# An MLP up projection by seven block products instead of eight, with the output projection in two token passes and u kept in DRAM

### What is the reference?

```
h = rmsnorm(x, norm1_g) * (1 + scale1) + shift1
...                                      # projections, attention, Hyena convolution, gates -> merged
x = x + gate1 * (merged @ w_out)         # w_out 1024 x 1024
h2 = rmsnorm(x, norm2_g) * (1 + scale2) + shift2
u = square(relu(h2 @ w_up))              # w_up 1024 x 4096
x = x + gate2 * (u @ w_down)             # w_down 4096 x 1024
y = rmsnorm(x, final_g)
```

### What was edited?

The up projection takes its weights in 16 pairs of units (256 rows of u) and cuts each pair into four blocks of 128 x 512, and the tokens into two pairs of pieces (256 with 256 columns, 384 with 384), each cut in two halves of the channels. For each pair of units and each pair of pieces, seven block products (1 to 7) of half the depth replace the eight of the plain product. Three of the seven weight factors (`s1` to `s4` less one, made per pair of units on VectorE) and four of the token factors (`t1` to `t4`, made once on VectorE) are sums or differences of blocks; each factor is split into hi and lo. Products 1, 6, 7 and 4 are added up in one PSUM bank and copied out between them; the others are added to the copies on VectorE.

The up projection now runs whole before the down projection. u goes to a DRAM tensor as it is made; the down projection loads it group by group, splits it (hi on ScalarE, lo on GpSimd and VectorE) and keeps its former matmuls. The residual goes to DRAM after the output projection and returns for the down projection. The output projection goes over the tokens in two passes (first 640, then 640 columns, in pieces of 256 and 384), each loading and splitting all its weights. The semaphores are also cleared once more ahead of the stage before.

The diff, cut to its core:

```diff
 GEMM_BANKS = 4
 W_SLOTS = 4
 GT = 4
 GROUPS = FF // P // GT
-LATE = KD - 2
-OUT, UP, DOWN = range(3)
+
+
+def out_jobs():
+
+    jobs = [(n, n, c) for n in range(KD) for c in (0, 1)]
+    jobs += [(KD + n, n, c) for n in range(KD - 2) for c in (2, 3)]
+    jobs += [(KD + n, n, c) for c in (2, 3) for n in (KD - 2, KD - 1)]
+    return jobs
+
+
+def up_products():
+
+    begun = [(0, i, g) for i in (1, 2) for g in range(2)]
+    first = [(0, i, 0) for i in (5, 6, 3, 7, 4)]
+    early = [(1, 1, 0), (1, 2, 0)]
+    second = [(0, i, 1) for i in (5, 6, 3, 7, 4)]
+    rest = [(q, i, g) for q in range(1, PAIRS_UP) for i in (1, 2, 5, 6, 3, 7, 4) for g in range(2)]
+    order = begun + first + early + second + [x for x in rest if x not in early]
+    parts = [(0, i, 0) for i in (1, 2, 5, 6, 3, 7, 4)] + early + [(0, i, 1) for i in (1, 2, 5, 6, 3, 7, 4)]
+    return order, parts + order[len(parts):]
...
+    RECTIFIED = {job: n + 1 for n, job in enumerate(x for x in EMPTIED if x[1] == 4)}
+    MIXED = {job: n + 1 for n, job in enumerate(x for x in EMPTIED if x[1] in (2, 3, 7))}
+    GROUP_AT = {1: (0, 0), 2: (0, 1), 5: (1, 0), 6: (1, 1), 3: (2, 0), 7: (2, 1), 4: (3, 0)}
...
+        for p, (c, d) in enumerate(PARTS_OF):
+            w = QUADS[c][1]
+            size = 8 * HK * w
+            f["b11", p], f["b21", p] = (factor(f"{n}{p}", block_at[c] + i * size, w) for i, n in enumerate(("b11", "b21")))
+            f["b22", p], f["t1", p] = (factor(f"{n}{p}", block_at[d] + i * size, w) for i, n in enumerate(("b22", "t1")))
+            f["t2", p], f["t3", p] = (factor(f"{n}{p}", t_at + i * size, w) for i, n in enumerate(("t2", "t3")))
+            t_at += 2 * size
+            f["t4", p] = [x[:, HK:KD, QUADS[q][0]:QUADS[q][0] + w] for x, q in ((xr, d), (xr, c), (x1, c))]
+        FACTOR = {1: "b11", 2: "b21", 5: "t1", 6: "t2", 3: "b22", 7: "t3", 4: "t4"}
...
+        g_lo.append(st.over("glo3", g3_at + 4 * HK * P, [P, 1, HK, P], F32R))
+        tmp = x1[:, 0:2]
+        u_out = x1[:, 2:4]
+        u_raw, u_hi, u_lo = ([st.over(f"{n}{s}", at[s], [P, GT, T], dt) for s in range(2)] for n, at, dt in (
...
+        up_bank = {1: bank[0:2], 6: bank[0:2], 7: bank[0:2], 4: bank[0:2], 2: bank[2:4], 5: bank[4:6], 3: bank[4:6]}
+        down_bank = bank[2:6]
...
+            def store_u(job):
+
+                q, i, p = job
+                r = int(i == 4)
+                sp.wait_ge(made, MIXED[q, 7 if r else 3, p])
+                if r:
+                    sp.wait_ge(squared, RECTIFIED[job])
+                cols = quad(p)
+                dst = g.u[2 * q + r].rearrange("p (h t) -> p h t", h=2)[:, :, cols]
+                src = u_out[:, r].rearrange("p (h t) -> p h t", h=2)[:, :, cols]
+                sp.dma_start(dst, src).then_inc(u_stored[r][p], 16)
+
+            def load_u(group):
+
+                s = group % 2
+                if group >= 2:
+                    sp.wait_ge(u_l, 2 * group - 2)
+                    sp.wait_ge(u_l2, 2 * group - 2)
+                for k in range(GT):
+                    u = GT * group + k
+                    for p in range(2):
+                        sp.wait_ge(u_stored[u % 2][p], 16 * (u // 2 + 1))
+                    sp.dma_start(u_raw[s][:, k], g.u[u]).then_inc(u_in[s], 16)
 
...
+            def empty(job):
+                q, i, p = job
+                if i in (2, 3, 7):
+                    return
+                w = QUADS[PARTS_OF[p][0]][1]
+                act.wait_ge(up_mm, UP_AT[job] + 1)
+                src = up_bank[i][p][:, 0:w]
+                if i == 4:
+                    if q:
+                        act.wait_ge(u_stored[1][p], 16 * q)
+                    out = u_out[:, 1, up_cols(job)]
+                    act.activation(out, src, ACT.Relu).then_inc(rectified, 1)
+                    act.wait_ge(rectified, RECTIFIED[job])
+                    act.activation(out, out, ACT.Square).then_inc(squared, 1)
+                    return
+                if i == 1 and q == 0:
+                    act.wait_ge(t_made, 4 * p + 3)
+                elif i == 6:
+                    act.wait_ge(mixed, MIXED[q, 2, p])
+                elif q:
+                    act.wait_ge(mixed, MIXED[q - 1, 3 if i == 1 else 7, p])
+                act.activation(tmp[:, int(i == 5), quad(p)], src, ACT.Copy).then_inc(copied, 1)
...
+            def split_u(group):
+                s = group % 2
+                if group == 1:
+                    act.wait_ge(up_mm, len(UPS))
+                elif group >= 2:
+                    act.wait_ge(down_mm, LAST_DOWN[GT * (group - 1) - 1] + 1)
+                act.wait_ge(u_in[s], 16 * GT * (group // 2 + 1))
+                for k in range(GT):
+                    act.activation(u_hi[s][:, k], u_raw[s][:, k], ACT.Copy).then_inc(u_h, 1)
...
+            def up(job):
+                q, i, p = job
+                w = QUADS[PARTS_OF[p][0]][1]
+                s, at = GROUP_AT[i]
+                pe.wait_ge(gl_done, 4 * q + s + 1)
+                if q == 0:
+                    if i in (1, 2):
+                        pe.wait_ge(first_l, 2 * p + i)
+                    else:
+                        pe.wait_ge(low[FACTOR[i]], p + 1)
+                if i == 1:
+                    if q:
+                        pe.wait_ge(rectified, RECTIFIED[q - 1, 4, p])
+                    else:
+                        pe.wait_ge(added, len(OUTS) - 1 + p)
+                elif i == 2 and q:
+                    pe.wait_ge(mixed, MIXED[q - 1, 2, p])
+                elif i == 5 and q:
+                    pe.wait_ge(mixed, MIXED[q - 1, 3, p])
+                elif i == 6:
+                    pe.wait_ge(copied, COPIED[q, 1, p])
+                elif i == 3:
+                    pe.wait_ge(copied, COPIED[q, 5, p])
+                elif i == 7:
+                    pe.wait_ge(copied, COPIED[q, 6, p])
+                elif i == 4:
+                    pe.wait_ge(mixed, MIXED[q, 7, p])
+                hi, lo, _ = f[FACTOR[i], p]
+                for k in range(HK):
+                    mm_ = products(pe, up_bank[i][p][:, 0:w], g_hi[s][:, at, k], g_lo[s][:, at, k], hi[:, k], lo[:, k],
+                                  i in (1, 2, 5) and k == 0, i in (4, 2, 3) and k == HK - 1, True)
+                mm_.then_inc(up_mm, 1)
...
+            def tokens(name, p):
+                c, d = PARTS_OF[p]
+                top, bottom = x1[:, 0:HK], x1[:, HK:KD]
+                t1, t2 = f["t1", p][2], f["t2", p][2]
+                if name == "t1":
+                    dve.wait_ge(shifted, d * KD + HK)
+                    ins = dve.tensor_tensor(t1, top[:, :, quad(d)], top[:, :, quad(c)], ALU.subtract)
+                elif name == "t3":
+                    ins = dve.tensor_tensor(f["t3", p][2], bottom[:, :, quad(d)], top[:, :, quad(d)], ALU.subtract)
+                elif name == "t2":
+                    dve.wait_ge(shifted, d * KD + KD)
+                    dve.wait_ge(t_made, 4 * p + 1)
+                    ins = dve.tensor_tensor(t2, bottom[:, :, quad(d)], t1, ALU.subtract)
+                else:
+                    dve.wait_ge(t_made, 4 * p + 2)
+                    dve.wait_ge(first_l, 2 * p + 2)
+                    ins = dve.tensor_tensor(bottom[:, :, quad(c)], bottom[:, :, quad(c)], t2, ALU.subtract)
+                ins.then_inc(t_made, 1)
...
+            def weight_sums(q):
+                if q >= PAIRS_UP:
+                    return
+                for s in range(2):
+                    dve.wait_ge(*landed(N_OUT + 2 * q + s))
+                if q:
+                    dve.wait_ge(gl_done, 4 * q - 1)
+                else:
+                    dve.wait_ge(mm, LAST_OUT[N_OUT - W_SLOTS] + 1)
+                a11, a12 = raw[0][:, 0:HK], raw[0][:, HK:]
+                a21, a22 = raw[1][:, 0:HK], raw[1][:, HK:]
+                s1, s2, s4, s3 = (sums_w[:, i] for i in range(4))
+                dve.tensor_tensor(s1, a21, a22, ALU.add).then_inc(sums_made, 1)
+                dve.wait_ge(sums_made, 4 * q + 1)
+                dve.tensor_tensor(s2, s1, a11, ALU.subtract).then_inc(sums_made, 1)
+                dve.wait_ge(sums_made, 4 * q + 2)
+                dve.tensor_tensor(s4, a12, s2, ALU.subtract).then_inc(sums_made, 1)
+                dve.tensor_tensor(s3, a11, a21, ALU.subtract).then_inc(sums_made, 1)
...
+            def empty(job):
+                q, i, p = job
+                if i in (1, 5, 6, 4):
+                    return
+                w = QUADS[PARTS_OF[p][0]][1]
+                r = int(i == 7)
+                out = u_out[:, r, up_cols(job)]
+                dve.wait_ge(up_mm, UP_AT[job] + 1)
+                dve.wait_ge(copied, COPIED[q, {2: 1, 3: 6, 7: 5}[i], p])
+                if q and i in (2, 7):
+                    dve.wait_ge(u_stored[r][p], 16 * q)
+                dve.tensor_tensor(out, up_bank[i][p][:, 0:w], tmp[:, r, quad(p)], ALU.add).then_inc(mixed, 1)
+                dve.wait_ge(mixed, MIXED[job])
```

(306 more changed lines are left out.)

650 lines of the change are left out of this document (399 added, 251 removed).

### What did one profiled run look like?

The page is one execution under the profiler, slowest core; times in us unless marked ns, Lnnn a source line. Parts: engine busy times, 40 slices in busy tenths (PEclk is TensorE's granted clock), DMA queues, the critical chain, the costliest instruction groups (busy, mean ns, idle before and its releaser), DMA issues. The chain is left out here.

```text
span 2738.7 us, 35942 instructions
## 1 busy us (share of the span) xinstructions
PE 2623.9 (96%) x14658; PEld 2241.8 (82%) x14658; DVE 1272.0 (46%) x1851; ACT 901.1 (33%) x1528; POOL 796.4 (29%) x504
## 2 busy tenths in 40 slices
PE   6779999899999999999999799999999999999998
PEld 3568888788888898888887688888888888888887
DVE  8878765365655445444886611444121221212216
ACT  5342221155555445544311611323112122121121
POOL 2449982001101110100344232204223233232230
PEclk9889999999999999999999999999999999999999
DMA  8777765512313231310878321401111110111102
GB/s 281 248 264 231 238 217 197 197 57 94 107 50 116 97 113 41 116 71 39 297 236 281 142 93 58 146 16 54 39 39 35 36 46 31 43 36 38 39 31 77
DMA packets 101690, 314.21 MB, mean 115 GB/s; under 512 B 12181, under 2 KB 29687, under 8 KB 101142
## 3 DMA queue, kind: packets, MB, share of 16 engines
q1 hardware_dynamic: 81558, 241.64, 25.6%
q0 software_dynamic: 19968, 70.26, 7.8%
HBM read 232.70 MB, written 70.78 MB: 111 GB/s over the span
## 5 line engine op out<-in xcount | busy, mean ns | idle before, releaser
L2677 DVE SCALAR_TENSOR_TENSOR tl_x<-tl_b,all_mod,tl_x 128x512 f32<-128x512 f32 (+1 forms) x216 | 142.7, 662 | 351.5 <-PE tl_b L90 348.5
L88 PE MATMUL at_out<-h_hi,hd_nexthi 128*128 128x424 f32 (+1 forms) x672 | 264.8, 394 | 6.4 <-PEq L80 3.5
L88 PE MATMUL tl_b<-tl_hi,tl_whi 128*128 128x512 f32 (+1 forms) x720 | 255.5, 355 | 2.4 <-ACT tl_r L2512 2.4
L89 PE MATMUL tl_b<-tl_lo,tl_whi 128*128 128x512 f32 (+1 forms) x720 | 255.0, 354 | 0.0
L90 PE MATMUL tl_b<-tl_hi,tl_wlo 128*128 128x512 f32 (+1 forms) x720 | 254.7, 354 | 0.0
L723 DVE TENSOR_REDUCE at_nmax<-at_s 128x1 f32<-128x1280 f32 (+1 forms) x160 | 196.9, 1273 | 105.0 <-PE at_s L592 104.2
L541 POOL TENSOR_TENSOR hd_nextlo<-at_raw,hd_nexthi 128x1024 fp32r<-128x1024 f32 x26 | 61.4, 2361 | 629.6 <-ACT hd_nexthi L641 629.6
L89 PE MATMUL at_out<-h_lo,hd_nexthi 128*128 128x424 f32 (+1 forms) x672 | 239.9, 357 | 0.0
L90 PE MATMUL at_out<-h_hi,hd_nextlo 128*128 128x424 f32 (+1 forms) x672 | 239.7, 357 | 0.0
L2767 DVE TENSOR_TENSOR tl_r<-tl_r 128x512 f32<-128x512 f32 (+1 forms) x96 | 65.7, 686 | 356.3 <-ACT tl_r L2512 356.3
L676 ACT ACTIVATE at_e<-at_s,at_nmax 128x1280 f32<-128x1280 f32 (+1 forms) x160 | 185.3, 1159 | 135.7 <-DVE at_nmax L723 135.7
(11 more groups left out here) (336 smaller groups left out, 6224.8 us busy)
## 6 DMA issues: line engine op xcount, KB each, us to landing
hy_tab<-in_hy_tab POOLq DMA_DIRECT2D x68, 512.0 KB, 6.0
mg_nextraw<-in_w_tail SPq DMA_DIRECT2D x36, 512.0 KB, 3.5
tl_raw<-in_w_tail SPq DMA_DIRECT2D x36, 512.0 KB, 3.6
hd_wa<-in_w_adaT SPq DMA_DIRECT2D x32, 512.0 KB, 4.4
at_raw<-in_w_proj SPq DMA_DIRECT2D x26, 512.0 KB
s_gatesT<-at_pad SPq DMA_DIRECT2D x16, 640.0 KB, 2.9
mg_gate<-s_gatesT SPq DMA_DIRECT2D x16, 640.0 KB, 5.1
s_spec<-fd_ob SPq DMA_DIRECT2D x38, 256.0 KB, 4.4
```

Source lines behind the costliest of these rows:

```text
L88: pe.matmul(out, w_hi, x_hi, start=first, stop=False)
L89: pe.matmul(out, w_hi, x_lo, start=False, stop=False)
L2677: dve.scalar_tensor_tensor(out=x1[:, n, at:at + m], in0=bank[x % GEMM_BANKS][:, 0:m], scalar=g.mod[:, gate, SEG_OF[c]:SEG_OF[c] + 1], in1= ...
```

### How long did it take before?

| | |
|---|---|
| time, median of 3 runs | 2742.16 us (2737.09 to 2744.59) |
| span of the profiled execution | 2738.7 us |
| TensorE matmuls (PE) | 2623.9 us busy, 96% of the span, 14658 matmuls |
| TensorE weight loads (PEld) | 2241.8 us, 82% |
| VectorE (DVE) | 1272.0 us, 46% |
| ScalarE (ACT) | 901.1 us, 33% |
| GpSimd (POOL) | 796.4 us, 29% |
| mean DMA | 115 GB/s |

### What did the forecast say?

TensorE was taken to bound the kernel where the change acts. Sum: 2742 - 47 (up projection) + 2 (output projection) + 18 (waits at two seams) = 2715 us, range 2698 to 2742; faster 0.76, same 0.12, slower 0.12.

### Faster or slower?

Slower: a run takes 0.75% more time than it did.

| | before | after |
|---|---|---|
| time, median | 2741.65 us (2737.09 to 2744.59) | 2761.43 us (2756.79 to 2764.15) |
| span of the profiled execution | 2738.7 us | 2754.7 us |

The kernel became slower, by 0.75%: ratio 1.0075, 95% interval 1.0062 to 1.0087. (The account of the change needs a correction and an addition: of the seven weight factors four, `s1` to `s4`, are sums or differences of blocks, not three; and the four pieces of tokens have 256, 384, 256 and 384 columns in this order, the first paired with the third and the second with the fourth.)

What follows compares the result with a forecast made beforehand.

Steps and rivals of the forecast that it cites:

- the price of these two ends: Start of the up projection and start of the down projection: TensorE waits of 10 us more and 8 us more, 18 us.
- The matmuls: Up projection: seven products for 16 pairs of weight units cut TensorE's matmuls from 441 to 394 us, 47 us less.
- No lasting wait in the loop: Up projection's pairs: added splits and small operations, some 9 us per engine against 24.6 us of TensorE, cause no lasting wait.
- The way to the slower side that was named: Up projection: about half a microsecond of slack; a 3 us miss in each of 16 pairs adds 48 us, 2763 us; slower 0.12.
- The start of the up projection: Last token blocks, their differences and weight sums must be split while four products (7 us) cover; 10 us more TensorE idling.
- The chain of splits: Start of the up projection: last token blocks, differences and weight sums must all be split while four products (7 us) cover.
- The start of the down projection: u returns from DRAM while ScalarE stands still for it: 8 us more.
- The output projection: Its smaller pieces, 384 matmuls of each width, take 112.5 us where it took 110.2; 2 us more in the sum.

Runs made afterwards that it cites:

- the later split: Against the kernel with the change: VectorE makes its lo tiles of u for the second group behind the fourteenth of the first group's 24 adds; 2739.54 us.

### Why was the prediction wrong?

The forecast was 2715 us, 27 less than before; the kernel took 2761.43 us, 20 more: ratio 1.0075 (1.0062 to 1.0087).

The main cause: the seven products took 43.7 us of matmuls off the tail (991.7 to 948.0 us, each counted at its full rate), but TensorE's waits grew from 14.0 to 63.6 us, 43.2 of these 49.6 us at the two ends of the up projection, and the clock and small gaps lost from 12.8 to 25.1 us. The step of the prediction that failed is the price of these two ends: it put 18 us there for waits (10 and 8), and nothing for the clock. The largest wait that it missed, 17.4 us in one piece, comes from the order of VectorE's program; with that order alone changed the kernel took 2739.54 us.

- *The matmuls.* The forecast was 47 us less in the up projection and 2 more in the output projection, 45 less in sum; by the distances in the trace it was 43.7. Right, and so was the way to it: the distance between starts at two widths, not the busy time, which counts overlaps.
- *No lasting wait in the loop.* Right. From 1905 to 2230 us TensorE was busy for all 325.00 us at a granted clock of 1.00, with 0.146 us for each matmul (0.1465 forecast). The way to the slower side that was named, 3 us lost in each of the 16 pairs of weight units, 2763 us in all, came within 2 us of the time by luck: that loss did not occur.
- *The start of the up projection.* 10 us more were estimated. Measured: the waits rose by 16.8 us (7.5 to 24.3), and lost clock by about 7. The 10 us were not worked out. The chain of splits was named, but where the prediction prices operations, it takes those of each engine at the lengths that they have in the kernel before, one engine beside the other. Here VectorE's operations with two SBUF inputs and GpSimd's took turns: subtractions of 1.1 us took 3.4. With six of GpSimd's splits replaced by copies on ScalarE (which leaves part of the computation out) the waits there were 15.7 us, and the kernel took 2747.55 us, 13 less by the ratios to before. How much of the 16.8 us is the turn-taking stays open. What remains there looks like a chain over ScalarE, VectorE and GpSimd that four products, 7 us in all, can't cover; no run took it away.
- *The start of the down projection.* 8 us were estimated for u coming back while ScalarE stands still. That was there in two pieces: 5.7 us for a copy of a PSUM bank that stood in ScalarE's program behind its wait for u and the hi parts made of it, and 3.1 us for VectorE, busy with the lo tiles of u. Their sum, 8.8 us, is close to the estimate. What was missed is one more wait, of 17.4 us in one piece: in VectorE's program the split for the second group stood ahead of the third add of the first, and that u was still to be loaded behind the whole residual. The waits there were 26.4 us in sum. With that one split moved behind the fourteenth of the group's 24 adds the waits there were 8.2 us and the kernel took 2739.54 us, 0.9996 (0.9986 to 1.0005) of before: this placement alone made the difference between slower and no change.
- *The output projection.* 2 us were estimated for its smaller pieces. They were right as matmuls; another 6.5 us of waits came, 4.8 at its start and 1.7 at the norm of the first half of the tokens. That they came because only 640 columns, and no longer 1280, cover the splits of each row of channels is likely for the start, and not tested.
- *The clock.* It was left out of the sum, and with small gaps it took 12.3 us more. Granted 1.00 before at the start of the up projection, it was 0.76 from 1840 to 1905 us after TensorE had begun to wait, and 0.84 from 2300 to 2340 us.

With the split of u moved and the six splits replaced by copies the kernel took 2729.15 us, 0.9963 (0.9950 to 0.9976) of before, with part of the computation left out; with the split of u moved and GpSimd's six splits made by VectorE, nothing left out, 2734.39 us, 0.9977 (0.9967 to 0.9987). Shown are the price of the misplaced split and that the smaller products do pay. That VectorE and GpSimd take turns is shown by the ends of the operations; its price is not. The copies on ScalarE also changed when the parts were ready, and with the six splits on VectorE the profiled tail was no shorter than with the split of u moved alone (1020.5 and 1020.6 us), so that the 5 us between the two kernels' times are not traced to the start of the up projection.

### What carries over to other kernels?

When a change makes a loop cheaper by breaking a fusion, price the new seams, the ends of the stages that are now apart, first. Go through each engine's program in its own order and ask what its next instruction waits for, and who stands behind it: an early preparation for later work, put ahead of work that is due now, stops the due work for as long as its input takes (17.4 us here). Don't add up VectorE's and GpSimd's operations as if they ran side by side where VectorE reads two SBUF tensors; and don't take the length of one operation from one execution there, since which of the two waits can change.

### What did the runs show of the hardware that was not expected?

VectorE and GpSimd locked each other out both ways, and not always in the same order. In the kernel with the change they alternated, operation by operation. With six of GpSimd's splits replaced by copies, four operations of VectorE followed one another from 1843.49 to 1848.12 us, and a split of GpSimd that takes 2.4 us alone stood for 6.67 us, about as if it had waited for all four:

```profile
1843.68 6.67 POOL L2924 TENSOR_TENSOR tl_glo<-tl_sumsw,tl_ghi 128x1024 fp32r<-128x1024 f32 x1 [16.42 <-ACT tl_ghi L2712]
```

With the split of u moved, and all of GpSimd's splits in place, the same happened: four operations of VectorE in a row, and a split of GpSimd that stood for 5.55 us.

At a granted clock of 0.50 a matmul with 256 columns started 0.21 us after the one before, against 0.12 us at 1.00, so where the clock fell, idle stretches of TensorE cost more than their own length. It did not fall behind every wait: before the change 7.5 us of waits at the same place left it at 1.00. The clock's share differs between executions: the start of the up projection lost 10.8 us to clock and small gaps with the change and 8.8 us, with the same instructions there, with the later split.
